# Projection begun with four token tiles in slabs by depth, last stage by feature column with tanh gates

**Profile.** The page is one execution under the profiler, slowest core; times in us unless marked ns, Lnnn a source line. Parts: engine busy times, 40 slices in busy tenths (PEclk is TensorE's granted clock), DMA queues, the critical chain, the costliest instruction groups (busy, mean ns, idle before and its releaser), DMA issues. The chain is left out here.

```text
span 902.1 us, 13888 instructions; the slowest of 8 cores (898.0 to 902.1 us)
## 1 busy us (share of the span) xinstructions
PE 857.7 (95%) x5302; PEld 728.8 (81%) x5302; DVE 468.2 (52%) x988; ACT 426.6 (47%) x747; POOL 186.6 (21%) x166
## 2 busy tenths in 40 slices
PE   2999999999999999999969999999989999999996
PEld 1888888888788888888847888877668999999986
DVE  4876333443534432000069998788737668546541
ACT  3455333234422334113255778767766565436631
POOL 0132320024200242003311323321300212008210
PEclk9999999999999999999999999999999999999999
DMA  6474142236622265595543516555036445415201
GB/s 168 136 211 163 50 138 86 79 95 188 184 79 86 94 182 187 172 258 156 141 151 113 156 50 201 183 165 166 20 103 186 135 141 163 130 50 192 77 23 46
DMA packets 69841, 119.55 MB, mean 133 GB/s; under 512 B 6240, under 2 KB 49424, under 8 KB 67344
## 3 DMA queue, kind: packets, MB, share of 16 engines
q1 hardware_dynamic: 69776, 118.67, 43.1%
HBM read 89.27 MB, written 29.38 MB: 132 GB/s over the span
## 5 line engine op out<-in xcount | busy, mean ns | idle before, releaser
L169 PE MATMUL p_acc<-p_w_hi,h_hi 128*128 128x512 f32 x608 | 242.4, 399 | 16.7 <-DVE p_w_lo L466 14.1
L171 PE MATMUL p_acc<-p_w_hi,h_lo 128*128 128x512 f32 x608 | 238.1, 392 | 0.0
L170 PE MATMUL p_acc<-p_w_lo,h_hi 128*128 128x512 f32 x608 | 237.5, 391 | 0.0
L169 PEld LDWEIGHTS p_acc<-p_w_hi,h_hi 128*128 128x128 f32 x608 | 114.9, 189 | 39.5 <-DVE p_w_lo L466 14.1
L171 PEld LDWEIGHTS p_acc<-p_w_hi,h_lo 128*128 128x128 f32 x608 | 114.7, 189 | 24.6
L170 PEld LDWEIGHTS p_acc<-p_w_lo,h_hi 128*128 128x128 f32 x608 | 115.1, 189 | 22.5
L466 POOL TENSOR_TENSOR p_w_lo<-p_w_raw,p_w_hi 128x1024 fp32r<-128x1024 f32 x28 | 66.8, 2393 | 273.3 <-ACT p_w_hi L505 273.3
L1020 ACT ACTIVATE d_w_t<-d_turn 128x384 f32<-128x384 f32 (+1 forms) x120 | 61.9, 541 | 54.0 <-PE d_turn L1183 54.0
L1114 DVE CUSTOM_DVE_ANT_0 e<-l_banks,dist 128x512 f32<-128x512 f32 x32 | 20.8, 687 | 109.1 <-PE l_banks L1170 108.8
L1170 PE MATMUL l_banks<-k,q 64*128 64x512 f32 (+2 forms) x504 | 71.2, 401 | 6.4 <-DVE d_neg_top L1114 5.2
L541 ACT ACTIVATE p_v_stage<-p_acc,p_inv 128x512 f32<-128x512 f32 x32 | 21.8, 688 | 100.1 <-PE p_acc L171 78.4
(11 more groups left out here) (212 smaller groups left out, 1581.7 us busy)
## 6 DMA issues: line engine op xcount, KB each, us to landing
w_raw<-in_w_rest SPq DMA_DIRECT2D x46, 512.0 KB, 4.7
p_w_raw<-in_w_in SPq DMA_DIRECT2D x32, 512.0 KB, 5.2
k<-k_parts SPq DMA_DIRECT2D x16, 1024.0 KB, 10.7
k_parts<-p_n_parts SPq DMA_DIRECT2D x44, 256.0 KB, 2.5
k_z<-in_x_columns SPq DMA_DIRECT2D x16, 512.0 KB, 5.2
v_rows<-p_v_stage SPq DMA_DIRECT2D x32, 256.0 KB, 4.0
v<-v_rows SPq DMA_DIRECT2D x8, 1024.0 KB, 8.0
k_parts<-last_parts SPq DMA_DIRECT2D x20, 256.0 KB, 2.5
```

Of the source, the lines that this page charges most:

```text
L169: pe.matmul(out, left[0], right[0], start=first, stop=False)
L170: pe.matmul(out, left[0], right[1], start=False, stop=False)
L171: return pe.matmul(out, left[1], right[0], start=False, stop=last)
```

**Old kernel.**

| what | value |
|---|---|
| median of 3 runs | 904.48 us (903.07 to 906.81) |
| the profiled execution's own time | 903.97 us |
| span of its slowest core | 902.1 us (cores 898.0 to 902.1) |
| TensorE matmuls (PE) | 857.7 us, 95% |
| TensorE weight loads (PEld) | 728.8 us, 81% |
| VectorE (DVE) | 468.2 us, 52% |
| ScalarE (ACT) | 426.6 us, 47% |
| GpSimd (POOL) | 186.6 us, 21% |
| mean granted TensorE clock of the slowest core | 0.990 |

**Reference program.**

```python
h = rms_norm(x, mix_norm_g[i])          # x: (1, 2048, 1024)
u = h @ w_in[i]                         # 1024 x 4096
dq, dk, dv, bq, bk, bv, z = jnp.split(u, IN_SPLIT_IDX, axis=-1)
...                                     # two kinds of attention, gate, projection
# second block, the part computed here last
q, k, v, z = jnp.split(xn @ w_in, [nq, nq + nkv, nq + 2 * nkv], axis=-1)
o = banded_attention(q_heads(q, B, T), kv_heads(k, B, T), kv_heads(v, B, T),
                     t5_table, SWA_WINDOW, sinks)        # window 128
x = x + (merge_heads(o, B, T) * jax.nn.silu(z)) @ w_out  # 1024 x 1024
return rms_norm_2(x, final_g)
```

**Patch.** The first unit takes four token tiles, and their x comes in five slabs by depth (128, 128, 256, 256, 256 of the 1024 rows of the transposed x, each for all four tiles). The hi and lo parts of these slabs are made straight from x, with the gain as the scale of the instruction, one instruction for each depth of 128; the first weight chunk goes through in two halves. TensorE does the four tiles of one depth before the next depth. The squares are summed across slabs, and x of the tiles 4 to 7 is prepared in another order.

In the last stage z, the attention values and the gated product y are held by feature (feature on the partitions, token along the free axis). The values' matmuls write 128 tokens for 64 features; the sixteen transposes of y fall away, and the reciprocal totals are spread over the partitions by 32 matmuls with the identity. Silu is written as half z times (1 + tanh(half z)), in pieces of 256 columns, with keep and gate on VectorE and tanh on ScalarE. ScalarE copies the transposed weights of every other step. All late weights' lo parts are made on VectorE. The output projection goes by halves of the depth, y is made in four batches of 512 columns, and the final norm and store go by half rows, with the mean on VectorE and the power on GpSimd.

```diff
...
@@ -230,7 +231,9 @@
     FIRST_OF_LAST_WIDE = FIRST_UNIT[LAST_WIDE]
     STEPS, CHUNKS, RAWS, ACCS, STAGES, TURNED, XS = 4, 5, 2, 5, 2, 3, 3
     TOTAL_CHUNKS = STEPS * len(IN_GROUPS)
-    EARLY_TILES = 4
+    SLABS = [(0, 1), (1, 2), (2, 4), (4, 6), (6, 8)]
+    EARLY_TILES = 6
+    SINGLE = len(SLABS) - len(FIRST_TILES)
     def kind_of(u):
         return IN_GROUPS[UNITS[u][0]][0]
...
@@ -324,8 +330,37 @@
         v_stored = ph.sems("v_stored", STAGES)
         block = ph.block()
-        def x_of(t):
-            return z1[:, t % XS].rearrange("p (k n) -> p k n", n=P)
+        def item_of(t):
+            return t + SINGLE
+        def slabs_columns(i):
+            first, last = SLABS[i]
+            return len(FIRST_TILES) * first * P, len(FIRST_TILES) * last * P
+        def x_slot(i):
+            return max(i - 1, 0) % XS
+        def x_flat(i):
+            if i < 2:
+                return z1[:, 0, i * BANK:(i + 1) * BANK]
+            return z1[:, x_slot(i)]
+        def gained_flat(i):
+            return gained_x[(i - len(SLABS)) % 2][:, :, :].rearrange("p k n -> p (k n)")
+        def slab_columns(i):
+            first, last = SLABS[i]
+            x = x_flat(i).rearrange("p (t k n) -> p k t n", t=len(FIRST_TILES), n=P)
+            return [(kt, x[:, kt - first]) for kt in range(first, last)]
+        def wait_x(eng, i):
+            if i == 0:
+                eng.wait_ge(x_first, 16)
+            else:
+                eng.wait_ge(x_loaded[x_slot(i)], 16 * ((i - 1) // XS + 1))
         def part_of(j, which):
...
@@ -427,19 +472,21 @@
                     ready.load_v(sp, 1)
             sp.dma_start(gain[:, :], a["mix_gain"]).then_inc(gain_loaded, 16)
-            load_x(0)
-            load_w(0)
-            load_x(1)
+            for half in range(2):
+                load_x(half)
+                load_w_half(half)
+            load_x(2)
             load_w(1)
-            load_x(2)
+            load_x(3)
             load_w(2)
+            load_x(4)
             load_w(3)
-            load_x(3)
-            load_x(4)
+            load_x(item_of(4))
+            load_x(item_of(5))
...
-                act.activation(x_of(t), x_of(t), ACT.Square).then_inc(squared, 1)
-            def make_h_hi(t):
-                act.wait_ge(gained, t + 1)
-                act.activation(h_hi[:, t], gained_x[t % 2][:, :, :], ACT.Copy).then_inc(h_hi_made, 1)
+            def square_x(i):
+                if i >= len(SLABS):
+                    act.wait_ge(gained, i - len(SLABS) + 1)
+                elif i:
+                    act.wait_ge(h_lo_made, i + 1)
+                act.activation(x_flat(i) if i else rows[:, 0], x_flat(i), ACT.Square).then_inc(squared, 1)
+            def make_h_hi(i):
+                if i < len(SLABS):
+                    wait_x(act, i)
+                    if i == 0:
+                        act.wait_ge(gain_loaded, 16)
+                    for kt, x in slab_columns(i):
+                        ins = act.activation(h_hi[:, 0:len(FIRST_TILES), kt], x, ACT.Copy, scale=gain[:, kt:kt + 1])
+                    ins.then_inc(h_hi_made, 1)
+                else:
+                    act.wait_ge(gained, i - len(SLABS) + 1)
+                    act.activation(h_hi[:, i - SINGLE].rearrange("p k n -> p (k n)"), gained_flat(i), ACT.Copy)                       .then_inc(h_hi_made, 1)
+            def make_w_hi_half(half):
+                act.wait_ge(w_loaded[0] if half else w_first, 16)
+                act.activation(w_hi[:, 0, half], w_raw[:, 0, half], ACT.Copy).then_inc(w_hi_made if half else w_hi_first, 1)
             def make_w_hi(n):
...
+            for half in range(2):
+                make_h_hi(half)
+                make_w_hi_half(half)
+            for n in range(1, STEPS):
+                make_h_hi(n + 1)
+                make_w_hi(n)
+                square_x(n)
+                if n == 1:
+                    square_x(0)
+            square_x(STEPS)
+            for t in (4, 5):
+                make_h_hi(item_of(t))
...
+                if i >= len(SLABS) + 2:
+                    dve.wait_ge(h_lo_made, i - 1)
+                out, x = (flat.rearrange("p (k n) -> p k n", n=P) for flat in (gained_flat(i), x_flat(i)))
+                dve.tensor_tensor(out, x, gain[:, :].unsqueeze(2).to_broadcast([P, KT, P]), ALU.mult).then_inc(gained, 1)
+            def make_h_lo(i):
+                dve.wait_ge(h_hi_made, i + 1)
+                if i < len(SLABS):
+                    for kt, x in slab_columns(i):
+                        ins = dve.scalar_tensor_tensor(
+                            out=h_lo[:, 0:len(FIRST_TILES), kt], in0=x, scalar=gain[:, kt:kt + 1],
+                            in1=h_hi[:, 0:len(FIRST_TILES), kt].bitcast(F32), op0=ALU.mult, op1=ALU.subtract)
+                else:
+                    ins = dve.tensor_tensor(h_lo[:, i - SINGLE].rearrange("p k n -> p (k n)"), gained_flat(i),
+                                            h_hi[:, i - SINGLE].rearrange("p k n -> p (k n)").bitcast(F32), ALU.subtract)
+                ins.then_inc(h_lo_made, 1)
+            def make_w_lo_half(half):
+                dve.wait_ge(w_hi_made if half else w_hi_first, 1)
+                dve.tensor_tensor(w_lo[:, 0, half], w_raw[:, 0, half], w_hi[:, 0, half].bitcast(F32), ALU.subtract)\
+                   .then_inc(w_lo_first, 1)
+            def sum_slab(i):
+                dve.wait_ge(squared, i + 1)
+                total = rows[:, 0]
+                if i == 1:
+                    dve.wait_ge(squared, 1)
+                    dve.tensor_tensor(total, total, x_flat(i), ALU.add).then_inc(halved, 2)
+                else:
+                    dve.wait_ge(halved, i)
+                    square = x_flat(i).rearrange("p (t k n) -> p k t n", t=len(FIRST_TILES), n=P)
+                    by_tile = total.rearrange("p (t n) -> p t n", n=P)
+                    dve.tensor_tensor(by_tile, by_tile, square[:, 0], ALU.add).then_inc(summed, 1)
+                    dve.wait_ge(summed, i - 1)
+                    dve.tensor_tensor(by_tile, by_tile, square[:, 1], ALU.add).then_inc(halved, 1)
             def sum_squares(t):
-                dve.wait_ge(squared, t + 1)
-                flat = x_of(t).rearrange("p k n -> p (k n)")
+                i = item_of(t)
+                dve.wait_ge(squared, i + 1)
+                done, flat = len(SLABS) - 2 + 2 * (t - len(FIRST_TILES)), x_flat(i)
                 dve.tensor_tensor(flat[:, 0:D // 2], flat[:, 0:D // 2], flat[:, D // 2:D], ALU.add).then_inc(summed, 1)
-                dve.wait_ge(summed, 2 * t + 1)
+                dve.wait_ge(summed, done + 1)
                 dve.tensor_tensor(flat[:, 0:D // 4], flat[:, 0:D // 4], flat[:, D // 4:D // 2], ALU.add).then_inc(summed, 1)
-                dve.wait_ge(summed, 2 * t + 2)
+                dve.wait_ge(summed, done + 2)
                 dve.tensor_tensor(squares_total(t), flat[:, 0:P], flat[:, P:2 * P], ALU.add).then_inc(halved, 1)
             def keep_mean(t):
-                dve.wait_ge(totalled, t // 2 + 1)
+                dve.wait_ge(totalled, max(1, t // 2))
                 dve.tensor_scalar(stat[:, t:t + 1], sq[:, t:t + 1], 1.0 / D, EPS, ALU.mult, ALU.add).then_inc(rooted, 1)
             def fill_gains():
...
+                    put_gain_in(item_of(4))
+                sum_slab(n)
+            sum_slab(STEPS)
+            for t in FIRST_TILES:
+                keep_mean(t)
+            make_h_lo(item_of(4))
+            put_gain_in(item_of(5))
+            make_h_lo(item_of(5))
+            for t in (4, 5):
+                sum_squares(t)
             for u in range(len(UNITS)):
                 for t in tiles_after(u):
-                    put_gain_in(t)
+                    put_gain_in(item_of(t))
                 for t in tiles_after(u):
-                    make_h_lo(t)
+                    make_h_lo(item_of(t))
                     sum_squares(t)
+                if u == 1:
+                    make_w_lo(dve, 4).then_inc(w_lo_made, 1)
                 if u < LAST_UNIT[0]:
                     for t in tiles_of(u + 1):
                         keep_mean(t)
...
@@ -731,16 +825,37 @@
                 else:
                     pe.wait_ge(gated, gates_until[u] + i + 1)
+            def first_tiles(step):
+                for half in range(2):
+                    kt = 2 * step + half
+                    if step == 0:
+                        pe.wait_ge(w_lo_first, half + 1)
+                        pe.wait_ge(h_lo_made, half + 1)
+                    elif half == 0:
+                        pe.wait_ge(w_lo_made, step)
+                        pe.wait_ge(h_lo_made, step + 2)
+                    if kt == KT - 1:
+                        total_squares(FIRST_TILES)
+                    for t in FIRST_TILES:
+                        mm = three_passes(pe, acc[:, t], (h_hi[:, t, kt], h_lo[:, t, kt]), (w_hi[:, step, half], w_lo[:, step, half]),
```

(314 more changed lines are left out.)

222 lines of the change are left out of this document (116 added, 106 removed).

**Forecast.** TensorE, busy 95% of the span, was taken as the bound, with time to gain where it stands still or runs at half clock: start and end. 904.5 less 5 from the start, last stage even, gives 899.5 us, range 895 to 904.

**Effect.** The kernel now needs 1.1% less time.

The changed kernel takes 895.01 us (median, 894.45 to 896.84) against 905.64 us for the kernel before on the same chip (903.07 to 907.17): ratio 0.9889, interval 0.9859 to 0.9919, so 10 us or 1.1% faster. The profiled execution has a span of 893.2 us on its slowest core.

The account below looks back on a forecast made before the run.

Parts of the forecast that it names:

- the start: Start of the projection: about 19.5 us lost before, about 14.5 with smaller pieces of preparation, a gain of 5 us.
- the last stage even: Last stage: waits and lower clock saved, TensorE's 5 us of new work and about 1 us saved at the end come out even.
- These three terms: Start: first matmul at 11 us, four microseconds at half pace (2 lost), and one microsecond waited for.
- The waits in the last stage: Last stage: TensorE's 3.6 us of waits for copied weights mostly go, since ScalarE takes every other copy.
- waits and clock: Last stage: 3.6 us of waits mostly go, and with them about 1.5 us at the lower clock after the longest.
- TensorE's work: Last stage: values cost the same, the spread adds 7 us, sixteen transposes falling away save 1.7: 5 us more.
- the price: Spread in the last stage: 32 matmuls of two records each, 64 times 0.11, or 7 us.
- The tail: After the last matmul, 6.8 us until the end: squares, scaling and store by half rows save about 1 us.
- The way to the other side: Step chain: VectorE falls behind, TensorE waits a microsecond at half the sixteen steps, clock falls: 909 us; over 0.5% slower, chance 0.07.

**Why the prediction was right on the start and wrong on the last stage.**

**The outcome.** The forecast was 899.5 us (range 895 to 904), 5 us faster, all of it from the start, with the last stage even. The kernel takes 895.01 us, 10 us faster: twice the forecast gain, and inside the range by 0.01 us, which is luck. About half is the start and half the last stage, and the main cause of the last stage's half is one placing: VectorE now makes the lo parts of the late weights one step after ScalarE's hi parts. Moved alone in the kernel before, this took the last stage from 89.8 to 85.4 us (mean of the cores, up to the last matmul), where the whole rewrite brought it to 85.0. Taken back alone in the changed kernel it cost 11 us, 906.44 against 895.01, and VectorE then stood 22.2 us before lo parts.

**The start, right with its size.** The first matmul was to come at 11 us, with 2 us lost at half pace and one waited for, and to gain 5 us. These three terms add up to 14 us lost; the prediction wrote 14.5 for them, and by its own terms the gain was 5.5 of the 19.5 us lost before. With only the start changed the kernel took 901.42 us against 905.82, 4.4 us less. In the whole change the gain was 5.1 us at the last store of the projection and 4.3 when the last stage began. Two terms were off, one each way: the first matmul came at 8.19 us on the slowest core (9.3 on the mean of the cores, 13.3 before), and the waits after it were 3.0 us where 1 was put, since the second half of the first weight chunk, the second chunk and a later tile's lo part came late. The pace was about as put: until 11.34 us the matmuls start about 0.43 us apart, and from 11.66 on 0.23. That 0.43 us for 512 columns is 1.2 columns per ns, the lower level of the clock (1.2 GHz), although the profile's granted clock for 8 to 11 us reads 1.00.

**The waits in the last stage, right that they go, wrong why.** TensorE's 3.6 us of waits for the copied transposed weights (3.15 on the mean of the cores) were to go because ScalarE takes every other copy. With all copies back on VectorE, and the lo parts still a step later, the changed kernel took 895.10 us and no wait for a copy returned. The copies were late because VectorE, which runs its instructions in order, stood before lo parts for a hi part that ScalarE makes after the exponentials of the same step: 14.0 us of standing in seven places before (one of them just ahead of the last stage), 0.3 us after. The row of TensorE's wait named the copy; VectorE's own waits named what held the copy up, and the prediction did not ask for them. The size was about right: waits and clock were put at 5 us, and the placing alone gave 4.4. Of these TensorE's waits for copies, 3.15 us before and 0.6 with the placing alone, are 2.5; the granted clock rose from 0.98 to 1.00 over 98 us, some 2 by these rounded figures.

**TensorE's work, the step that failed.** TensorE's work in the last stage was to grow by 5 us: the values (the products with the transposed weights) unchanged, the spread of the reciprocal totals over the partitions 7 us, less 1.7 for the transposes. The values fell from 0.84 to 0.59 us a step; their stationary operand now has 64 columns and not 128, and the moving one 128 and not 64. The first product behind them in a step with z takes 0.32 instead of 0.17 us in the chain, so a step of 3.49 us takes 3.37, and if all sixteen steps gave as much this is 1.9 us less, an estimate. The spread's 16 records take 0.87 us, four times that is 3.5 and not 7: the price was taken from records with 128 stationary columns, and the spread's have 64 and alternate between the two halves of the partitions. With the halves one after the other they took 1.35 us, four times that is 5.4, so 1.6 of the 7 us go with the shape and 1.9 with the alternating. The transposes that fall away took 0.90 and 0.87 us. Together 3.5 less 1.8 less 1.9, about nothing instead of plus 5. This is where the forecast's missing 5 us are. It agrees with the run in which only the placing was moved: with the old layout it is within 0.4 us of the new one up to the last matmul.

**The tail.** About 1 us was put on the half rows; from the last matmul to the end it took 7.1 us before and 6.4 after, 0.7.

**The way to the other side.** VectorE falling behind and TensorE waiting with a falling clock, 909 us, did not happen, but it was the right danger: with the lo parts in the same step as their hi parts, the changed kernel did just this and took 906.44 us. That TensorE's evenly spread z product protected it was my own second theory, and it fell too: with two quarters of that product in each of the first eight steps and eight in the ninth, as before, the kernel took 895.75 us.

What stays open: where the 0.8 us go that the start loses between the last v store and the last stage (0.4 to 0.9 us in the six kernels with the new start), and why the values, unlike the spread, take 0.59 us in either order.

**What to carry to other kernels.**

When one engine makes the first half of a pair and an in-order engine the second, put the second half one step behind: in the kernel before that one line was worth 4.4 us, four times what the rest of the last stage's rewrite gave (0.4 us up to the last matmul and 0.7 behind it). When a wait names a short copy, read the waits of the engine that makes the copy before pricing a remedy. Price short matmuls by rows with the same number of stationary and of moving columns and the same order of output partitions: 16 records taken at 0.11 us each, from rows with 128 stationary columns, took half of that here.

**What the runs showed of the hardware that was not expected.**

A float32 product with 64 stationary and 128 moving columns leaves in 74 ns a record (8 in 0.59 us), against 105 ns with 128 stationary and 64 moving (8 in 0.84). Products that write the two halves of the partitions in turn run at 54 ns a record and at 84 ns one half after the other (16 in 0.87 and in 1.35 us), but this held for the products with the identity, not for the values. The first product of 128 stationary columns behind a group with 64 takes 0.32 us in the chain instead of 0.17. At the start of the changed kernel the profile's granted clock reads 1.00 from 8 to 11 us while matmuls of 512 columns start 0.43 us apart, and from 11.66 us on 0.23.
